# Small products of the fourth mixer's attention in four groups of 32 output rows, and its diagonal by a predicated copy

## The chip, the cores and the metric

The kernel runs on one core of one Trainium2 chip. The metric is the device time in microseconds (us) of one execution. TensorE multiplies matrices out of SBUF into PSUM, VectorE (DVE), ScalarE (ACT) and GpSimd (POOL) do the elementwise work, SyncE (SP) issues the transfers of the weights. The TensorE clock was granted in full (1.00) over the whole profiled execution.

## The reference, cut to what matters

Four layers, each a token mixer and a gated FFN, on 512 tokens of 1024 channels. The change is in the fourth mixer, HGRN2: 8 heads, 128 key channels and 128 value channels per head, a linear recurrence with a gate per key channel:

```
q = proj_q * DK ** -0.5                      # (s, H, DK), H = 8, DK = DV = 128
f = lb + (1 - lb) * sigmoid(proj_f)          # gate of each key channel
k = 1 - f
decay[l, s] = exp(cum[l] - cum[s])           # l >= s, cum = running sum of log f
attn[l, s]  = sum_k q[l, k] * decay[l, s, k] * k[s, k]
o[l] = sum_s attn[l, s] * v[s]  +  (q[l] * exp(cum[l])) @ state
state = exp(total) * state + (k * exp(total - cum)).T @ v
y = rmsnorm(o) * silu(g)
```

Everything is in float32. The result of the recurrence doesn't depend on the length of the chunk in which it is computed.

## The kernel before, in words

**The whole.** Activations lie with channels on the 128 partitions and the 512 tokens along the free axis. Every weight product is made of two: the weights and the activations are split into a big part (float32 rounded, `w_big`, `x_big`) and a small rest (bf16, `w_rest`, `x_rest`). For each panel of 1024 weight words ACT makes the big part (`round_until`, L250), POOL the rest (`weights_gpsimd`, L266, four pieces), and TensorE runs the big products (`in_big`, L295) and the rest's (`in_rest`, L305). Four panels are held at once. Each engine has its own instruction stream in program order; semaphores tie them together. There is no planner at run time: the order of each stream is written by Python.

**The order of the fourth mixer.** `hgrn_events` counts slots. Slot 8h + i brings the half tile `half(h, i)` of the input projection: 4 big and 4 rest products, two slots per tile, the four tiles of a head being the gate, q, i and g in that order. Five slots later (`HG_LEVEL_AT`) come the eight steps of that head's attention, `level(h, n)` with n = 0 to 7, one to a slot; eight more slots later its tail (`tail(h, t)`, t = 0 to 8), spread over slots. So in a slot TensorE does a half tile, then one level of the attention of a head, then a piece of a tail of the head before it. VectorE does the level first and the half tile after it. At the end of the last head early steps of the output projection (`early`) stand where the half tiles stood.

**The attention.** A chunk has 128 tokens and there are four (`NC`). Level n = 0 is the diagonal, l = s. Levels n = 1 to 7 have a block length B of 1, 2, 4, 8, 16, 32, 64 (`LEVELS`): for each pair of neighbouring blocks of B tokens they give the products of the keys of the first block with the queries of the second. `ks` holds the keys, already carried by the decay to the end of their block, `qp` the queries, carried from its beginning. Queries of second blocks make half of a chunk, 64 columns.

- `rows(h, n)` (L1835) makes n = 0 to 5: per chunk one product of all 128 keys (the stationary operand) with the 128 queries (n = 0) or the 64 queries of second blocks (n = 1 to 5). Output partitions are keys, columns are queries. It makes far more than is wanted; the wanted parts are taken by a mask. A float32 product shows in the trace as two weight loads and two matmuls, so four products are "x8". The result goes to PSUM bank 5 (n even or 0) or 6.
- `blocks(h, n)` (L1846) makes n = 6 and 7 (B = 32 and 64): per pair of blocks one product of just B keys with B queries, written to the PSUM partitions of those keys. B = 32 has two products per chunk, in output partitions 0 to 31 and 64 to 95 ("x16", 128*32), B = 64 has one, in 0 to 63 ("x8", 128*64).

VectorE, in `level(h, n)`, waits for the product (`hgrn_level`). For n >= 1 it multiplies the pair decays (L2015), the queries of second blocks (L2016) and the keys of first blocks (L2018) for the next level, then copies the wanted parts of PSUM into `attn` by a mask of whole numbers (L2028, copy_predicated). For n = 0 it multiplies PSUM by the identity into `attn`, all 512 columns (L2033); so everything off the diagonal is zero before the other levels write to it:

```
ident = k.c("ident").unsqueeze(1).to_broadcast([P, NC, P])
dve.tensor_tensor(attn, ps, ident, ALU.mult)
```

TensorE's level n + 1 waits for L2018 of level n (`hgrn_update`); level 0 waits for the keys (L1987) and for q out of PSUM (L1988); and level n waits until the copy of level n - 2 has read its bank (`hgrn_attn`).

**The tail.** t = 0: TensorE transposes i (L1858), ACT copies it out (L1919). t = 1: transposes of the keys (L1864), which wait for that copy, since both use bank 4; ACT copies (L1923). t = 2: chunk states (L1869), DVE folds them (L2041, L2044). t = 3: o from `attn` (L1877) and from the states (L1880); ACT squares (L1927). t = 4: mean (L1885), inverse root on ACT (L553, L556). t = 6: DVE norm (L2049). t = 7: DVE gate (L2054), ACT big part of y (L1935). t = 8: DVE rest of y (L2057). On ACT the L1935 of one head stands in the stream before the L1919 of the next.

**The beginning.** `hgrn_vector` computes the lower bounds of the gates in small operations, each waited for (`Chain`, L1961 to L1967), then waits for the inverse root of the norm (`norm_vector(dve, k, 6)`) and for the masks, and goes on with the first half tile (L1980).

Of the kernel before, what the change touches and what calls it, by code (L numbers as in the profile page):

```python
# [20 lines left out]
ALU = mybir.AluOpType  # L21
# [5 lines left out]
I32 = mybir.dt.int32  # L27

P = 128
# [13 lines left out]
NC = S // P  # L43
# [78 lines left out]
LEVELS = [1, 2, 4, 8, 16, 32, 64]  # L122
# [194 lines left out]
def in_begin(pe, k, job, i):  # L317

    pe.wait_ge(k.s("panel_big"), k.rounds(k.panel0[job] + i))
    pe.wait_ge(k.s("banks_free"), k.free(job, i))  # L320
# [250 lines left out]
def norm_vector(dve, k, c):  # L571
    dve.wait_ge(k.s("rstd"), c + 1)
# [7 lines left out]
def norm_tensor(pe, k, c):  # L580

    if c == 0:
        pe.wait_ge(k.s("params_landed"), 32)
    pe.wait_ge(k.s("sq_summed"), (DT - 1) * (c + 1))
    pe.matmul(k.ps[:, 4, :], k.c("mean"), k.sqsum[:, :], start=True, stop=True
              ).then_inc(k.s("norm_summed"), 1)
# [1146 lines left out]
HG_LEVEL_AT = 5  # L1733
HG_TAIL_AT = HG_LEVEL_AT + 8
HG_TAIL = 9
HG_BLOCKED = 32
HG_LATE = (0, 1, 2, 3, 4, 5, 7, 8, 9)


# [44 lines left out]
def in_halves(t, B):  # L1784

    return t.rearrange("p (n two b) -> p n two b", two=2, b=B)


def hgrn_tensor(pe, k):
    b = HgrnBuffers(k)  # L1790
    job = "hgrn_in"
    chunk = [slice(c * P, (c + 1) * P) for c in range(NC)]

    def half(h, i):
        n, part = 4 * h + i // 2, i % 2
        if part == 0:
            in_begin(pe, k, job, n)
        fresh = 6 if n == 0 else None
        in_big(pe, k, job, n, 4 * part, 4 * part + 4, fresh=fresh)
        if n == 1 and part == 0:  # L1800
            norm_tensor(pe, k, 6)
        pe.wait_ge(k.s("panel_split"), k.split(job, n))
        in_rest(pe, k, job, n, 4 * part, 4 * part + 4, fresh=fresh)

    def early(i, _):
        _, o, k0, k1 = HG_EARLY[i]
        pe.wait_ge(k.s("hgrn_y_split"), k1)
        out_steps(pe, k, "hgrn_out", o, k0, k1, k.y1, k.y2)

    def level(h, n):  # L1810
        if n == 0:
            pe.wait_ge(k.s("hgrn_gates"), 3 * h + 2)
            pe.wait_ge(k.s("banks_free"), k.evicted(job, 4 * h + 1))
        elif n == 1:
            pe.wait_ge(k.s("hgrn_gates"), 3 * h + 3)
        else:
            pe.wait_ge(k.s("hgrn_update"), 21 * h + 3 * (n - 1))
        done = 8 * h + n
        if done >= 2:
            pe.wait_ge(k.s("hgrn_attn"), done - 1)  # L1820
        if n and LEVELS[n - 1] >= HG_BLOCKED:
            mm = blocks(h, n)
        else:
            mm = rows(h, n)
        mm.then_inc(k.s("hgrn_level"), 1)

    def rows(h, n):

        for c in range(NC):
            if n:  # L1830
                out = k.ps[:, 5 + n % 2, c * P // 2:(c + 1) * P // 2]
                rhs = in_halves(b.qp[:, h % 2, chunk[c]], LEVELS[n - 1])[:, :, 1, :]
            else:
                out, rhs = k.ps[:, 5, chunk[c]], b.q[:, h % 2, chunk[c]]
            mm = pe.matmul(out, b.ks[:, h % 2, chunk[c]], rhs, start=True, stop=True)  # L1835
        return mm

    def blocks(h, n):

        B = LEVELS[n - 1]  # L1840
        for c in range(NC):
            for first in range(0, P, 2 * B):
                keys = slice(c * P + first, c * P + first + B)
                queries = slice(c * P + first + B, c * P + first + 2 * B)
                at = c * P // 2 + first // 2
                mm = pe.matmul(k.ps[first:first + B, 5 + n % 2, at:at + B], b.ks[:, h % 2, keys],  # L1846
                               b.qp[:, h % 2, queries], start=True, stop=True)
        return mm

    def tail(h, t):  # L1850
        if t == 0:
            pe.wait_ge(k.s("banks_free"), k.evicted(job, 4 * h + 2))
            if h:
                pe.wait_ge(k.s("hgrn_rstd_log"), h)
            else:
                pe.wait_ge(k.s("rstd_log"), 7)
            for c in range(NC):
                mm = pe.transpose(k.ps[:, 4, chunk[c]], b.i[:, h % 2, chunk[c]], k.c("ident"))  # L1858
            mm.then_inc(k.s("hgrn_turned_i"), 1)
        elif t == 1:  # L1860
            pe.wait_ge(k.s("hgrn_i_t"), h + 1)
            pe.wait_ge(k.s("hgrn_update"), 21 * (h + 1))
            for c in range(NC - 1):
                mm = pe.transpose(k.ps[:, 4, chunk[c]], b.ks[:, h % 2, chunk[c]], k.c("ident"))  # L1864
            mm.then_inc(k.s("hgrn_turned_k"), 1)
        elif t == 2:
            pe.wait_ge(k.s("hgrn_k_end"), h + 1)
            for c in range(NC - 1):
                mm = pe.matmul(k.ps[:, 4, chunk[c]], b.k_end[:, c, :], b.i_t[:, c, :], start=True, stop=True)  # L1869
            mm.then_inc(k.s("hgrn_kv"), 1)  # L1870
        elif t == 3:
            pe.wait_ge(k.s("hgrn_state"), 3 * (h + 1))
            pe.wait_ge(k.s("hgrn_attn"), 8 * (h + 1))
            if h:
                pe.wait_ge(k.s("hgrn_y_split"), h)
            for c in range(NC):
                mm = pe.matmul(k.ps[:, 7, chunk[c]], b.i_t[:, c, :], b.attn[:, h % 2, chunk[c]],  # L1877
                               start=True, stop=c == 0)
                if c:
                    mm = pe.matmul(k.ps[:, 7, chunk[c]], b.state[:, c - 1, :], b.qp[:, h % 2, chunk[c]],  # L1880
                                   start=False, stop=True)
            mm.then_inc(k.s("hgrn_o"), 1)
        elif t == 4:
            pe.wait_ge(k.s("hgrn_sq"), h + 1)
            pe.matmul(k.ps[:, 4, :], k.c("mean"), k.sq[:, h % 2, :], start=True, stop=True  # L1885
                      ).then_inc(k.s("hgrn_sum"), 1)

    do = {"half": half, "level": level, "tail": tail, "early": early}
    for what, h, i in hgrn_events():
        do[what](h, i)  # L1890
# [64 lines left out]
def hgrn_vector(dve, k):  # L1955
    b = HgrnBuffers(k)
# [3 lines left out]
    chain = Chain(dve, k, "hgrn_lb", 4)  # L1960
# [5 lines left out]
    chain(dve.tensor_scalar(b.half_range, b.lb, -0.5, 0.5, ALU.mult, ALU.add))  # L1966
    chain(dve.tensor_scalar(b.middle, b.lb, 0.5, 0.5, ALU.mult, ALU.add))  # L1967
    norm_vector(dve, k, 6)
    dve.wait_ge(k.s("mixer_landed"), 128)

    def half(h, i):
# [28 lines left out]
    def level(h, n):  # L2000
        if n:

            B = LEVELS[n - 1]
            blocks = S // (2 * B)
            pd = b.pd[n - 1].rearrange("p (n two) -> p n two", two=2)
            first, second = pd[:, :, 0], pd[:, :, 1]
            wide = [P, blocks, B]
            qp = in_halves(b.qp[:, h % 2, :], B)[:, :, 1, :]
            ks = in_halves(b.ks[:, h % 2, :], B)[:, :, 0, :]
            dve.wait_ge(k.s("hgrn_level"), 8 * h + n + 1)  # L2010
            if n > 1:
                dve.wait_ge(k.s("hgrn_update"), 21 * h + 3 * (n - 1))
            else:
                dve.wait_ge(k.s("hgrn_gates"), 3 * h + 3)
            dve.tensor_tensor(b.pd[n], first, second, ALU.mult).then_inc(k.s("hgrn_update"), 1)  # L2015
            dve.tensor_tensor(qp, qp, first.unsqueeze(2).to_broadcast(wide), ALU.mult  # L2016
                              ).then_inc(k.s("hgrn_update"), 1)
            dve.tensor_tensor(ks, ks, second.unsqueeze(2).to_broadcast(wide), ALU.mult  # L2018
                              ).then_inc(k.s("hgrn_update"), 1)
            dve.wait_ge(k.s("hgrn_attn"), 8 * h + n)  # L2020
        else:
            dve.wait_ge(k.s("hgrn_level"), 8 * h + 1)
        attn = b.attn[:, h % 2, :].rearrange("p (c l) -> p c l", c=NC)
        if n:
            attn = attn.rearrange("p c (n two b) -> p c n two b", two=2, b=B)[:, :, :, 1, :]
            ps = k.ps[:, 5 + n % 2, 0:S // 2].rearrange("p (c n b) -> p c n b", c=NC, b=B)
            mask = b.masks[:, n - 1, :].rearrange("p (n b) -> p n b", b=B).unsqueeze(1)
            dve.copy_predicated(attn, mask.to_broadcast([P, NC, P // 2 // B, B]), ps  # L2028
                                ).then_inc(k.s("hgrn_attn"), 1)
        else:  # L2030
            ps = k.ps[:, 5, :].rearrange("p (c l) -> p c l", c=NC)
            ident = k.c("ident").unsqueeze(1).to_broadcast([P, NC, P])
            dve.tensor_tensor(attn, ps, ident, ALU.mult).then_inc(k.s("hgrn_attn"), 1)  # L2033

    def tail(h, t):
        y = k.ps[:, 7, :]
# [705 lines left out]
```

## Time and profile before

| | us |
|---|---|
| median of 3 runs | 1795.45 (1795.18 to 1797.73) |
| profiled execution | 1795.28 |
| its span, first to last instruction | 1793.5 |
| TensorE matmuls busy | 1741.7 (97% of the span) |
| VectorE busy | 1157.9 (65%) |
| ScalarE busy | 1128.8 (63%) |
| GpSimd busy | 1229.0 (69%) |
| the chain that ended last, share on TensorE | 73% |
| fourth mixer, first level product to last tail product | 1320.08 to 1525.93 |

The profiled execution took 1.8 us more than its span. Busy time is a union of an engine's instructions; matmuls are pipelined, so a matmul row lasts longer than the time that it takes from its neighbours, and "PE busy" can be near the full span while weight loads set the pace. PEld is TensorE's weight load. "128*32 128x32 f32" is a product of 128 contraction rows into 32 output partitions with a moving operand of 32 columns.

### The profile page before, as it was taken

The page shows a single profiled execution, that of the slowest core. Times are in us where ns is not written, and L with a number is a line of the kernel's source. Part 1 is how long each engine was busy: PE and PEld are TensorE (multiplying, and loading weights), DVE is VectorE, ACT ScalarE, POOL GpSimd, SP SyncE. Part 2 cuts the span into 40 slices and gives each one's busy share as a digit, 9 for nine tenths or more (in the row PEclk, how much of TensorE's full clock was granted, in tenths as well). Part 3 has the DMA queues.
Part 4 walks back from the last instruction along what each step waited for, and adds up shares of the span by engine and source line. Part 5 has one row for each costly group of instructions (what it writes and reads, how often), then busy time and mean ns, then how long its engine had stood idle before and what let it go on. Part 6 is the DMA issues. An engine that isn't in the chain of part 4 may idle for free.

```text
span 1793.5 us, 24675 instructions
## 1 busy us (share of the span) xinstructions
PE 1741.7 (97%) x8466; PEld 1075.6 (60%) x8624; DVE 1157.9 (65%) x1872; ACT 1128.8 (63%) x1581; POOL 1229.0 (69%) x1788
## 2 busy tenths in 40 slices
PE   7989999999999999999999999999999999999999
PEld 3546666655555556666666766666667766566665
DVE  6886777137888755776237857774267787577720
ACT  8887666456887666666464877665444444866641
POOL 7847777876655567778875657777864444577785
PEclk9999999999999999999999999999999999999999
DMA  7333444555223235444443024444432232344443
GB/s 267 106 95 129 147 148 138 161 158 149 83 86 98 88 98 172 144 150 146 153 137 94 25 71 146 153 145 148 154 117 83 71 95 71 98 157 145 144 157 122
DMA packets 65604, 226.41 MB, mean 126 GB/s; under 512 B 8149, under 2 KB 9173, under 8 KB 64981
## 3 DMA queue, kind: packets, MB, share of 16 engines
q1 hardware_dynamic: 64236, 221.88, 38.2%
q10 hardware_dynamic: 1245, 2.95, 0.5%
q8 instruction: 69, 1.13, 0.3%
q14 instruction: 54, 0.44, 0.1%
HBM read 222.51 MB, written 2.10 MB: 125 GB/s over the span
## 4 chain that ended last, share of the span: by engine, by line
PE 73%; DVE 10%; ACT 8%; issue 5%; POOL 2%; DMA 1%; ACTq 0%; SPq 0%; DVEq 0%; POOLq 0%
PE psum L295 21%; PE psum L305 20%; PE psum L337 12%; PE psum L341 11%; PE psum L1835 2%; ACT w_big L250 1%; POOL w_rest L266 1%; DMA y_rest<-in_ssd_tables 1%; DVE psum L1621 1%; PE psum L2235 1%; ACT psum L1468 1%; PE psum L2270 1%; DVE arena L2018 1%; DVE psum L1706 1%; PE psum L2252 1%
## 5 line engine op out<-in xcount | busy, mean ns | idle before, releaser
L266 POOL TENSOR_TENSOR w_rest<-w_panel,w_big 128x256 bf16<-128x256 f32 x1660 | 1165.0, 740 | 480.9 <-ACT w_big L250 480.9
L295 PE MATMUL psum<-x_big,w_big 128*128 128x512 f32 x2248 | 655.7, 424 | 9.3 <-ACT x_big L387 7.2
L305 PE MATMUL psum<-x_rest,w_rest 128*128 128x512 bf16 x2145 | 540.8, 381 | 7.8 <-DVE x_rest L483 1.7
L250 ACT ACTIVATE w_big<-w_panel 128x1024 fp32r<-128x1024 f32 (+1 forms) x415 | 418.4, 1032 | 172.1 <-PE psum L341 93.6
L295 PEld LDWEIGHTS psum<-x_big,w_big 128*128 128x128 f32 x2248 | 415.8, 189 | 135.8 <-issue 27.0
L305 PEld LDWEIGHTS psum<-x_rest,w_rest 128*128 128x128 bf16 x2248 | 188.6, 98 | 283.1 <-issue 102.2
L701 DVE SCALAR_TENSOR_TENSOR psum<-ffn_raw,params,psum 128x512 f32<-128x512 f32 x352 | 264.4, 751 | 7.2 <-ACT psum L655 1.0
L693 DVE TENSOR_TENSOR ffn_raw<-psum,rstd 128x512 f32<-128x512 f32 x176 | 121.2, 691 | 139.2 <-PE psum L305 120.8
L655 ACT ACTIVATE psum<-ffn_raw,params 128x512 f32<-128x512 f32 x176 | 137.4, 782 | 102.1 <-DVE ffn_raw L693 101.8
L337 PE MATMUL psum<-g_big,w_big 128*128 128x512 f32 x704 | 199.4, 423 | 0.0
L547 DVE SCALAR_TENSOR_TENSOR x_resid<-psum,x_resid 128x512 f32<-128x512 f32 x64 | 43.8, 688 | 225.0 <-PE psum L341 202.2
L341 PE MATMUL psum<-g_rest,w_rest 128*128 128x512 bf16 x676 | 165.6, 381 | 1.5
L337 PEld LDWEIGHTS psum<-g_big,w_big 128*128 128x128 f32 x704 | 133.0, 189 | 36.1
L662 ACT ACTIVATE g_big<-psum 128x512 fp32r<-128x512 f32 x88 | 52.6, 597 | 111.1 <-DVE psum L710 111.1
L341 PEld LDWEIGHTS psum<-g_rest,w_rest 128*128 128x128 bf16 x704 | 61.1, 98 | 87.9 <-issue 26.5
L337 PE MATMUL psum<-y_big,w_big 128*128 128x512 f32 x320 | 107.7, 458 | 2.1 <-DVE y_rest L2057 1.1
L483 DVE SCALAR_TENSOR_TENSOR x_rest<-x_big,psum 128x512 bf16<-128x512 f32 x64 | 43.9, 686 | 91.8 <-ACT psum L391 91.8
L341 PE MATMUL psum<-y_rest,w_rest 128*128 128x512 bf16 x298 | 84.2, 383 | 2.7 <-POOL w_rest L266 2.1
L337 PEld LDWEIGHTS psum<-y_big,w_big 128*128 128x128 f32 x320 | 60.2, 191 | 18.7 <-issue 5.2
L710 DVE TENSOR_TENSOR psum<-psum,ffn_silu_out 128x512 f32<-128x512 f32 x88 | 61.5, 699 | 7.0 <-ACT ffn_silu_out L678 4.1
L387 ACT ACTIVATE x_big<-x_resid,shifted_gain 128x512 fp32r<-128x512 f32 x64 | 45.5, 710 | 32.2 <-DVE x_resid L547 31.6
L714 DVE SCALAR_TENSOR_TENSOR g_rest<-g_big,psum 128x512 bf16<-128x512 f32 x88 | 59.8, 680 | 2.7 <-ACT g_big L662 2.7
(262 smaller groups left out, 1789.4 us busy)
## 6 DMA issues: line engine op xcount, KB each, us to landing
w_panel<-in_up SPq DMA_DIRECT2D x176, 512.0 KB, 3.2
w_panel<-in_dn SPq DMA_DIRECT2D x64, 448.0 KB, 3.1
w_panel<-in_ssd_in SPq DMA_DIRECT2D x41, 512.0 KB, 3.6
w_panel<-in_dn SPq DMA_DIRECT2D x32, 512.0 KB, 3.2
w_panel<-in_hgrn_in SPq DMA_DIRECT2D x32, 512.0 KB, 3.6
w_panel<-in_lru_in SPq DMA_DIRECT2D x18, 512.0 KB, 3.3
w_panel<-in_ssd_out SPq DMA_DIRECT2D x16, 512.0 KB, 3.6
w_panel<-in_swa_in SPq DMA_DIRECT2D x12, 512.0 KB, 3.6
```

The costliest lines, as they stand in the source:

```text
L250: act.activation(k.w1[:, slot, 0:words], k.w[:, slot, 0:words], ACT.Copy, scale=(SHIFT - 1) / SHIFT).then_inc(k.s("panel_big"), 1)
L266: rest = pool.tensor_tensor(k.w2[:, slot, a], k.w[:, slot, a], k.w1[:, slot, a].bitcast(F32), ALU.subtract)
L295: pe.matmul(out, k.w1[:, slot, q * m:(q + 1) * m], k.x1[:, q, :], start=q == 0, stop=False)
L305: mm = pe.matmul(out, k.w2[:, slot, q * m:(q + 1) * m], k.x2[:, q, :], start=False, stop=q == DT - 1)
L337: pe.matmul(out, k.w1[:, slot, (q - p0) * P:(q - p0 + 1) * P], y1[:, q, :], start=q == 0, stop=False)
L341: mm = pe.matmul(out, k.w2[:, slot, (q - p0) * P:(q - p0 + 1) * P], y2[:, q, :], start=False, stop=q == kt - 1)
L655: act.activation(out, k.ffn_raw[:, j % 2, half, 2:], ACT.Identity, bias=k.p("ffn_conv_b", j + (l * 2 * FF_T + half * FF_T)), scale=k.p("ff ...
L662: act.activation(k.g1[:, j, :], k.ps[:, lin_bank(j), :], ACT.Copy, scale=1 / SHIFT).then_inc(k.s("ffn_hi"), 1)
L693: dve.tensor_tensor(k.ffn_raw[:, j % 2, half, 2:], k.ps[:, k.bank(job, i), :], k.rstd[:, :], ALU.mult).then_inc(k.s("banks_free"), 1)
L701: dve.scalar_tensor_tensor(out, k.ffn_raw[:, j % 2, half, tap:tap + S], k.p("ffn_conv_w", j + ((l * 3 + tap) * 2 * FF_T + half * FF_T)), o ...
L710: dve.tensor_tensor(out, out, k.ffn_silu[:, j % 2, :], ALU.mult).then_inc(k.s("ffn_gated"), 1)
L714: dve.scalar_tensor_tensor(k.g2[:, j, :], k.g1[:, j, :].bitcast(F32), 1 - SHIFT, k.ps[:, lin_bank(j), :], ALU.mult, ALU.add).then_inc(k.s( ...
```

## The change

`HG_BLOCKED` becomes `HG_BLOCK`, still 32. `blocks` becomes `wide` and is unchanged. `rows` becomes `narrow`: for n = 0 to 5 each chunk has four products instead of one, each of 32 keys with the queries of the same 32 tokens: 32 columns for n = 0, 16 for n = 1 to 5. Product number j of a chunk writes to PSUM partitions 32j to 32j + 31, and to the columns where those queries stood before. The rest of the 128 rows isn't written any more. The diagonal is copied by copy_predicated with the identity, read as whole numbers, as the mask, so `attn` keeps what it held off the diagonal; it is set to zero once, by a memset of both buffers (1024 columns), behind the wait for the norm at the beginning of the mixer, and waited for.

```
-        if n and LEVELS[n - 1] >= HG_BLOCKED:
-            mm = blocks(h, n)
-        else:
-            mm = rows(h, n)
-        mm.then_inc(k.s("hgrn_level"), 1)
+        (wide if n and LEVELS[n - 1] >= HG_BLOCK else narrow)(h, n).then_inc(k.s("hgrn_level"), 1)
 
-    def rows(h, n):
+    def narrow(h, n):
         for c in range(NC):
-            if n:
-                out = k.ps[:, 5 + n % 2, c * P // 2:(c + 1) * P // 2]
-                rhs = in_halves(b.qp[:, h % 2, chunk[c]], LEVELS[n - 1])[:, :, 1, :]
-            else:
-                out, rhs = k.ps[:, 5, chunk[c]], b.q[:, h % 2, chunk[c]]
-            mm = pe.matmul(out, b.ks[:, h % 2, chunk[c]], rhs, start=True, stop=True)
+            for first in range(0, P, HG_BLOCK):
+                keys = slice(c * P + first, c * P + first + HG_BLOCK)
+                if n:
+                    at, size = c * P // 2 + first // 2, HG_BLOCK // 2
+                    rhs = in_halves(b.qp[:, h % 2, keys], LEVELS[n - 1])[:, :, 1, :]
+                else:
+                    at, size, rhs = c * P + first, HG_BLOCK, b.q[:, h % 2, keys]
+                mm = pe.matmul(k.ps[first:first + HG_BLOCK, 5 + n % 2, at:at + size], b.ks[:, h % 2, keys], rhs,
+                               start=True, stop=True)
         return mm
...
     norm_vector(dve, k, 6)
+    chain(dve.memset(b.attn, 0.0))
     dve.wait_ge(k.s("mixer_landed"), 128)
...
         else:
+            dve.wait_ge(k.s("hgrn_lb"), 12)
             dve.wait_ge(k.s("hgrn_level"), 8 * h + 1)
...
-            ident = k.c("ident").unsqueeze(1).to_broadcast([P, NC, P])
-            dve.tensor_tensor(attn, ps, ident, ALU.mult).then_inc(k.s("hgrn_attn"), 1)
+            ident = k.c("ident").bitcast(I32).unsqueeze(1).to_broadcast([P, NC, P])
+            dve.copy_predicated(attn, ident, ps).then_inc(k.s("hgrn_attn"), 1)
```

## Rows read from the trace of the kernel before

**Rows 1.** The page's first part: busy us, share of the span, instructions.
```profile
PE 1741.7 (97%) x8466; PEld 1075.6 (60%) x8624; DVE 1157.9 (65%) x1872; ACT 1128.8 (63%) x1581; POOL 1229.0 (69%) x1788
```

**Rows 2.** Busy time by stretches of one head; the first line names the columns.
```profile
core 0: us, PE busy (x) PEld busy (x) DVE busy (x) ACT busy (x) POOL busy (x), PEclk, DMA share, GB/s
1386.91:1412.57 25.66, 25.12 (x163) 17.96 (x166) 19.80 (x42) 12.39 (x16) 12.50 (x16) 1.00 0.29 83
...
1489.57:1515.70 26.13, 24.23 (x172) 16.88 (x173) 19.77 (x45) 16.09 (x19) 12.49 (x16) 1.00 0.28 88
```

**Rows 3.** Timeline of TensorE: start us, us, what, [idle before <-releaser].
```profile
1378.90 0.68 PE L1877 MATMUL psum<-arena 128*128 128x128 f32 x4
...
1385.03 1.04 PE L305 MATMUL psum<-x_rest,w_rest 128*128 128x512 bf16 x3
1385.91 1.00 PE L1835 MATMUL psum<-arena 128*128 128x64 f32 x8
1386.72 1.17 PE L295 MATMUL psum<-x_big,w_big 128*128 128x512 f32 x4
1387.73 1.04 PE L305 MATMUL psum<-x_rest,w_rest 128*128 128x512 bf16 x4
1388.70 0.45 PE L1846 MATMUL psum<-arena 128*32 128x32 f32 x16
1389.07 1.19 PE L295 MATMUL psum<-x_big,w_big 128*128 128x512 f32 x4
1390.11 1.04 PE L305 MATMUL psum<-x_rest,w_rest 128*128 128x512 bf16 x4
```

**Rows 4.** Groups of instructions by form: busy us, mean ns | idle before.
```profile
L1835 PE MATMUL psum<-arena 128*128 128x64 f32 x320 | 40.4, 269 | 1.6 <-DVE arena L2018 1.6
...
L1846 PE MATMUL psum<-arena 128*32 128x32 f32 x128 | 3.6, 199 | 0.0
```

**Rows 5.** Timeline of TensorE in the second mixer, two groups of 64 output rows.
```profile
448.62 1.10 PE L1372 MATMUL psum<-arena 128*64 128x128 f32 x16
```

**Rows 6.** Timeline of VectorE in a head of the fourth mixer.
```profile
1375.72 0.29 DVE L2015 TENSOR_TENSOR arena<-arena 128x128 f32<-128x128 f32 x1 [1.29 <-PE psum L1835]
...
1376.60 0.73 DVE L2028 COPY_PREDICATED arena<-arena,psum 128x256 f32<-128x256 int32 x1
...
1378.08 0.73 DVE L2044 SCALAR_TENSOR_TENSOR arena<-arena,psum 128x128 f32<-128x128 f32 x2
...
1386.94 0.17 DVE L2015 TENSOR_TENSOR arena<-arena 128x16 f32<-128x16 f32 x1 [0.28 <-PE psum L1835]
...
1389.19 0.69 DVE L2015 TENSOR_TENSOR arena<-arena 128x8 f32<-128x8 f32 x1 [0.61 <-PE psum L1846]
...
1391.01 0.43 DVE L2028 COPY_PREDICATED arena<-arena,psum 128x256 f32<-128x256 int32 x1
...
1395.11 0.68 DVE L2033 TENSOR_TENSOR arena<-psum,consts 128x512 f32<-128x512 f32 x1
```

**Rows 7.** The chain of waits, in order of time: start us, us, what.
```profile
1397.02 0.60 ACT y_big L1935
1397.62 0.50 ACT arena L1919
...
1398.16 0.55 PE psum L1864 x3
```

**Rows 8.** The mixer's beginning: the two timelines, and the group of the longest memset.
```profile
1316.72 0.69 DVE L1980 TENSOR_TENSOR arena<-psum,rstd 128x512 f32<-128x512 f32 x1 [0.97 <-ACT rstd L556]
1319.11 0.68 DVE L1988 SCALAR_TENSOR_TENSOR arena<-psum,rstd 128x512 f32<-128x512 f32 x1
1320.08 1.05 PE L1835 MATMUL psum<-arena 128*128 128x128 f32 x8
L2556 DVE MEMSET rstd<- 128x512 f32 x1 | 0.5, 485 | 0.9 <-PEq L2732 0.9
```

**Rows 9.** Timeline of TensorE in the last head, fifth narrow level (n = 5).
```profile
1513.24 1.10 PE L1835 MATMUL psum<-arena 128*128 128x64 f32 x8 [0.65 <-DVE arena L2018]
```

More of the change, by code:

```diff
@@ L1735 @@
 HG_TAIL = 9
-HG_BLOCKED = 32
+HG_BLOCK = 32
 HG_LATE = (0, 1, 2, 3, 4, 5, 7, 8, 9)
@@ L1820, in level, with wide @@
             pe.wait_ge(k.s("hgrn_attn"), done - 1)
-        if n and LEVELS[n - 1] >= HG_BLOCKED:
-            mm = blocks(h, n)
-        else:
-            mm = rows(h, n)
-        mm.then_inc(k.s("hgrn_level"), 1)
-    def rows(h, n):
-        for c in range(NC):
-            if n:
-                out = k.ps[:, 5 + n % 2, c * P // 2:(c + 1) * P // 2]
-                rhs = in_halves(b.qp[:, h % 2, chunk[c]], LEVELS[n - 1])[:, :, 1, :]
-            else:
-                out, rhs = k.ps[:, 5, chunk[c]], b.q[:, h % 2, chunk[c]]
-            mm = pe.matmul(out, b.ks[:, h % 2, chunk[c]], rhs, start=True, stop=True)
+        (wide if n and LEVELS[n - 1] >= HG_BLOCK else narrow)(h, n).then_inc(k.s("hgrn_level"), 1)
+    def narrow(h, n):
+        for c in range(NC):
+            for first in range(0, P, HG_BLOCK):
[7 more added lines that the diff above has]
+                               start=True, stop=True)
         return mm
-    def blocks(h, n):
+    def wide(h, n):
         B = LEVELS[n - 1]
```

## The prediction

> **What bounds the kernel now.** First the page's busy times: TensorE is at 97%, the next engine at 69% [rows 1]. That says where to look, not what a change in one stage is worth. So second the stretches of the fourth mixer. One head takes 25.66 us, and the four windows beside it are as long; matmuls are busy for 25.12 of them, VectorE for 19.80, ACT and POOL for half [rows 2]. Third TensorE's timeline: from one L305 group to the next, with half a tile and one narrow level between, 2.70 us pass (1385.03 to 1387.73); with half a tile and the level of B = 32 between, 2.38 (1387.73 to 1390.11) [rows 3]. All else in these two slots is the same work.
>
> Fourth VectorE: in most slots it is idle until a product is done (1.29, 2.49, 0.28, 0.61 us) [rows 6]. But between 1389.19 and 1397.02 it never is, and the chain of waits goes on from there to ACT's y (0.60), to the copy L1919 and to TensorE's L1864 at 1398.16 [rows 7]. So a head has two parts. From L1864 to the B = 32 level TensorE sets the pace (16.2 us: 25.66 less the other part). From the B = 32 level (1388.70) to L1864 (1398.16) it is VectorE and ACT, 9.46 us [rows 3, 7]. Of the narrow levels, n = 2 to 5 lie in the first part, n = 0 and 1 in the second.
>
> **The narrow levels.** Now 8 pairs of load and matmul, 128 columns loaded, 64 moved. A group lasts 1.00 us and one of its matmuls 0.269 [rows 3, 4], so they start (1.00 - 0.27)/7 = 0.104 us apart. The diagonal, 128 columns moved, has (1.05 - 0.27)/7 = 0.111 [rows 8]. So the load sets the pace, and a load of 32 columns is worth something only if the more numerous products overlap.
>
> The nearest row is B = 32: 16 matmuls of 32 rows in two groups of output rows, (0.45 - 0.20)/15 = 0.0166 us apart [rows 3, 4]. If the two groups work beside each other, each has a matmul every 0.033. With two groups of 64 rows in the second mixer the interval is (1.10 - 0.27)/15 = 0.055, half of the diagonal's 0.111 at the same 128 moved columns [rows 5, 8]. So two groups do overlap, in loads and in streams. New: 32 matmuls in four groups, each with 32 loaded columns and 16 moved (32 for the diagonal). The bounds: all four overlap, 8 rounds as at B = 32, the same 0.25 us from first to last; only two overlap, 0.0166 x 31 = 0.51; none gains from a small product, 0.104 x 31 = 3.2; from below nothing, eight times 0.0166 (0.13), were the rounds of 16 moved columns twice as short. I take all four, plus 0.02 for two more starts in the last round: nothing in the two rows shows a part that the groups share. A slot then takes 2.38 + 0.02 = 2.40 instead of 2.70: **0.30 us less of TensorE per narrow level**. The drain from full products to grouped ones and back is inside the 2.38.
>
> A rule that speaks against the change: the Trainium skill (TensorE: Matmul & The Clock Gate, "Wait — 56ns, not 53.3ns?") says that matmul starts never come closer than about 25 ns, however small they are. If that held over all groups together, 32 matmuls would take an estimated 0.78 us and a slot 2.90. The B = 32 row disagrees: 16.6 ns. As a floor of one group it is kept by this trace.
>
> **When the product is done.** VectorE began its L2015 1.03 us after the narrow level's first matmul (1385.91 to 1386.94), and 0.49 after B = 32's (1388.70 to 1389.19), idle before both [rows 3, 6]. The grouped level starts 0.97 after the L305 group before it, the other 0.88. So VectorE gets a narrow level 1.03 - 0.49 - 0.09 - 0.02 = 0.43 us earlier.
>
> **A steady head.** From L1864 on: n = 2 is done 0.43 earlier, and VectorE, idle 1.29 before it, starts 0.43 earlier. Its work up to the states, L2044, ends at 1378.81, and L1877, which needs them, starts at 1378.90 [rows 3, 6]. TensorE could be there 2 x 0.30 = 0.60 earlier, the states only 0.43: 0.17 becomes a wait. Then n = 4 and n = 5 give 0.30 each; VectorE's 2.49 and 0.28 of idle time cover this, and its last idle 0.61 before B = 32's L2015 says that it isn't the bound there. Sum 0.43 + 0.60 = **1.0 us**. The second part stays 9.46: n = 0 and n = 1 make TensorE 0.60 earlier at L1864, which waits all of it out. Five such heads: 5.0.
>
> **The others.** From the first head's B = 32 to the second's, no y of a head before holds up L1919, so all six levels count, less the 0.17: 6 x 0.30 - 0.17 = 1.6. In the last head, where early output products leave TensorE idle, VectorE and TensorE take turns (n = 5 waits 0.65 for L2018 [rows 9]), and n = 2, 4 and 5 give their 0.43 in full: 1.3. After its B = 32 nothing changes: tail work on VectorE and ACT.
>
> **The memset.** It stands behind the wait for the norm's root, and L1980 starts as soon as that comes (idle 0.97) [rows 8], so nothing hides it on VectorE. 512 columns take 0.485 [rows 8]; 1024 between that and 0.97, I take 0.95 with its wait. Behind it are the whole first head's gates; level 0 waits for L1988, which ends at 1319.79, and starts at 1320.08 [rows 8]: slack about 0.25. So n = 0 starts 0.70 later. It and n = 1 give 0.30 + 0.43 = 0.73 back, and VectorE meets n = 1 when it did. From there n = 2 to 5 of the first head give 0.30 + 0.30 + 0.43 + 0.30 = 1.3 up to B = 32.
>
> **The diagonal's copy.** L2033 took 0.68 for 512 columns, in VectorE's unbroken part. A copy_predicated of 256 took 0.43, and 0.73 at B = 1 and 2, with runs of one and two elements [rows 6]. For 512 that bounds it by 0.43 and 2 x 0.73 = 1.46. The identity has runs of 128, so I go by the 0.43: 0.72, 0.04 more in seven heads: 0.3. Its new wait for the memset is long over. The two waits queue nothing new behind them.
>
> **Sum.** 1.3 + 1.6 + 5.0 + 1.3 = 9.2, less 0.3: 8.9. The profiled execution took 1795.28 (span 1793.5 and 1.8 around it), 0.17 under the median: 1795.28 - 8.9 = 1786.4, and for the median **1786.5 us**.
>
> **Rivals.**
> - *Partial.* The four groups overlap but share something (issue of twice the instructions, the reads), or VectorE's second part grows: an L2015 of 8 columns took 0.69 and one of 16 took 0.17 [rows 6], so collisions cost it 0.5 a time, and a shorter first part moves them. With half the gain of the main case, or one more collision per steady head: 4.5 to 6.5 less, 1789 to 1791, middle 1790. For it: VectorE holds 9.46 of each head. Against: B = 32's level already starts its products in such a rhythm.
> - *Two at a time.* 0.51 from first to last, 0.26 more than B = 32: a slot takes 2.64, 0.06 less than now, and the product is done 0.19 earlier. Steady head 4 x 0.06 = 0.24, five 1.2; the second 0.4; the last 0.6; the first pays 0.70 for the memset and gets some 0.6 back; the copy costs 0.3. In all 1.8: 1793.6. For it: no row has more than two groups.
> - *Slower: one floor per matmul.* If a matmul of four rotating groups costs 25 ns or more in a common step, a slot takes 2.38 + 0.53 = 2.91, 0.21 more than now: 4 x 0.21 in each steady head, 1.2 in the second, 1.5 with the memset in the first, 0.6 in the last and 0.3 for the copy: 7.8, or 1803; at 31 ns about 1813. It decides from (0.25 + 0.32)/32 = 17.7 ns per matmul on. For it: B = 32 is at 16.6, near that, and could be held by issue rather than by its groups. Against: 64-row groups halve too.
>
> **Chances.** Main case 0.60 (1784.5 to 1789), partial 0.17, two at a time 0.12, slower floor 0.08, still faster than the main case (VectorE's part shrinks too) 0.03. The range from 1783.5 to 1794 holds nearly all of the first three; it leaves out the floor and a rest. About 0.2% (3.6 us) is what a measurement here can tell from no change. Faster by more: main, most of partial, 0.76. Within: two at a time and a rest, 0.15. Slower: 0.09.
>
> **What would show it.** In the profile after: the narrow level as x32 of 128*32, 0.45 to 0.50 us long, in a slot of 2.40 (0.7 long: two at a time; 1.0: the floor). Steady heads of 24.6 to 24.7 us. L1864's wait for L1919 longer by 0.6, a new wait of L1877 for L2044. A MEMSET of 0.9 ahead of L1980. L2028's new neighbour for n = 0 at 0.72. The part from B = 32 to L1864 still at 9.5. The prediction is wrong if matmuls of four groups start more than 9 ns apart on average, or if that part moves by more than half a microsecond.

## The result, and the profile after

The changed kernel takes 1783.59 us (median of 4 runs, 1782.28 to 1784.42) where the kernel before took 1795.5: a ratio of 0.9932, 95% interval 0.9919 to 0.9944. That is 12 us less; I had forecast 9. The profiled execution took 1783.92 us, 11.4 less than its counterpart, with a span of 1782.0. The clock was granted in full in every profile read here; one of the twelve executions of `before_bursts` took 2201 us at a granted clock of 0.75, and its ratio leaves that one out.

The page's first part, after. TensorE's share is unchanged; DVE is 4.5 us less busy [rows 1].

```profile
PE 1734.2 (97%) x9776; PEld 1044.7 (59%) x9776; DVE 1153.4 (65%) x1873; ACT 1128.9 (63%) x1581; POOL 1230.5 (69%) x1788
```

Two steady heads, each from one B = 32 level to the next, as windows (columns as in [rows 2]). Before, every such head was 25.66 or 25.67 us long; now there are two lengths.

```profile
1360.30:1384.34 24.04, 23.19 (x311) 14.11 (x310) 18.23 (x42) 13.03 (x17) 12.83 (x17) 1.00 0.27 88
1384.34:1408.78 24.44, 23.19 (x310) 14.11 (x309) 19.19 (x42) 11.75 (x15) 11.87 (x16) 1.00 0.26 89
```

TensorE's timeline in the second of them (compare [rows 3]). L1833 is the narrow product, L1845 the wide one, L1863 the transposes of the keys, L1876 the products with `attn`.

```profile
1389.33 0.46 PE L1833 MATMUL psum<-arena 128*32 128x32 f32 x32
...
1392.10 0.45 PE L1833 MATMUL psum<-arena 128*32 128x16 f32 x32
1393.63 0.55 PE L1863 MATMUL psum<-consts,arena 128*128 128x128 f32 x3 [1.08 <-ACT arena L1918]
...
1398.96 0.44 PE L1833 MATMUL psum<-arena 128*32 128x16 f32 x32
1399.58 0.71 PE L1876 MATMUL psum<-arena 128*128 128x128 f32 x4 [0.17 <-DVE arena L2045]
...
1405.42 1.04 PE L305 MATMUL psum<-x_rest,w_rest 128*128 128x512 bf16 x4
1406.38 0.45 PE L1833 MATMUL psum<-arena 128*32 128x16 f32 x32
1406.76 1.21 PE L295 MATMUL psum<-x_big,w_big 128*128 128x512 f32 x4
1407.81 1.04 PE L305 MATMUL psum<-x_rest,w_rest 128*128 128x512 bf16 x4
```

What to see: 32 matmuls in 0.45 us, with 32 moved columns as with 16. From L305 to L305 the slot takes 2.39 us (1405.42 to 1407.81), where it took 2.70. L1876 has the new wait of 0.17 for the states. L1863, the transposes of the keys (L1864 before), waits 1.08 for ScalarE's copy, and 0.68 in the head with 24.04; before it was 0.36:

```profile
1398.16 0.55 PE L1864 MATMUL psum<-consts,arena 128*128 128x128 f32 x3 [0.36 <-ACT arena L1919]
```

VectorE in its unbroken part, first in the head with 24.04, then in the head with 24.44 (compare [rows 6]):

```profile
1360.79 0.38 DVE L2015 TENSOR_TENSOR arena<-arena 128x8 f32<-128x8 f32 x1 [0.53 <-PE psum L1845]
...
1364.84 0.68 DVE L1992 TENSOR_TENSOR arena<-arena 128x512 f32<-128x512 f32 x1
...
1366.11 0.74 DVE L2034 COPY_PREDICATED arena<-consts,psum 128x512 f32<-128x512 int32 x1
```

```profile
1384.83 0.57 DVE L2015 TENSOR_TENSOR arena<-arena 128x8 f32<-128x8 f32 x1 [0.73 <-PE psum L1845]
...
1389.07 0.90 DVE L1992 TENSOR_TENSOR arena<-arena 128x512 f32<-128x512 f32 x1
...
1390.55 0.73 DVE L2034 COPY_PREDICATED arena<-consts,psum 128x512 f32<-128x512 int32 x1
```

Before, that L2015 took 0.69 [rows 6], and L1992 took 0.97. GpSimd in the same two heads (each x4 is a burst of four pieces, one panel):

```profile
1360.41 3.44 POOL L266 TENSOR_TENSOR w_rest<-w_panel,w_big 128x256 bf16<-128x256 f32 x4 [2.90 <-ACT w_big L250]
1365.30 2.90 POOL L266 TENSOR_TENSOR w_rest<-w_panel,w_big 128x256 bf16<-128x256 f32 x4 [1.46 <-ACT w_big L250]
...
1383.79 3.40 POOL L266 TENSOR_TENSOR w_rest<-w_panel,w_big 128x256 bf16<-128x256 f32 x4 [2.03 <-ACT w_big L250]
1388.69 3.27 POOL L266 TENSOR_TENSOR w_rest<-w_panel,w_big 128x256 bf16<-128x256 f32 x4 [1.50 <-ACT w_big L250]
```

The second burst begins 0.46 us after L1992 in the first head and 0.38 before it in the second; L1992 takes 0.68 and 0.90. In the kernel before it began 0.31 before L1992:

```profile
1393.25 3.26 POOL L266 TENSOR_TENSOR w_rest<-w_panel,w_big 128x256 bf16<-128x256 f32 x4 [1.57 <-ACT w_big L250]
1393.56 0.97 DVE L1992 TENSOR_TENSOR arena<-arena 128x512 f32<-128x512 f32 x1
```

That it is the piece which VectorE waits for shows in the ends: the L2015 of 8 columns ends 0.02 us after a piece of the first burst ends, in all three heads (1361.16 and 1361.14, 1385.40 and 1385.38, before 1389.88 and 1389.86).

The mixer's beginning (compare [rows 8]): the memset, and L1980 right behind it.

```profile
1317.14 0.91 DVE L1968 MEMSET arena<- 128x1024 f32 x1 [1.23 <-PE psum L305]
1318.09 0.69 DVE L1980 TENSOR_TENSOR arena<-psum,rstd 128x512 f32<-128x512 f32 x1
```

Where the time came from, by the places that the prediction used. Each row is a difference of two starts in the timelines, in us. "VectorE's part" goes from a B = 32 level to the key transposes, "TensorE's part" from these to the next B = 32.

| stretch | before | after | measured | forecast |
|---|---|---|---|---|
| first small operation to first B = 32 | 25.12 | 23.81 | -1.31 | -1.3 |
| first head to second: VectorE's part | 9.06 | 8.48 | -0.58 | -0.6 |
| TensorE's part, first | 16.15 | 15.14 | -1.01 | -1.0 |
| TensorE's part, five heads, each | 16.20 | 15.14 | -1.06 | -1.0 |
| VectorE's part, six heads, mean | 9.46 | 9.10 | -0.36 | +0.04 |
| last TensorE's part | 14.45 | 13.29 | -1.16 | -1.3 |
| last B = 32 to first residual add | 19.31 | 19.33 | +0.02 | 0 |
| the mixer in all | 221.88 | 210.35 | -11.5 | -8.9 |

The six single values of VectorE's part after the change are 8.90, 9.29, 8.89, 9.32, 9.29 and 8.91.

### The profile page after: what moved, and what is told of

Read it like the earlier page. It is cut to its first block, busy times and chain, and to the rows that moved or that the text cites. A ratio compares the mean times of both kernels' runs of the same rounds, so it can differ in the third digit from the quotient of the medians.

```text
span 1782.0 us, 27146 instructions
## 1 busy us (share of the span) xinstructions
PE 1734.2 (97%) x9776; PEld 1044.7 (59%) x9776; DVE 1153.4 (65%) x1873; ACT 1128.9 (63%) x1581; POOL 1230.5 (69%) x1788
## 3 DMA queue, kind: packets, MB, share of 16 engines
q1 hardware_dynamic: 64236, 221.88, 38.6%
## 4 chain that ended last, share of the span: by engine, by line
PE 74%; DVE 12%; ACT 8%; issue 4%; DMA 1%; POOL 1%; SPq 0%; ACTq 0%; DVEq 0%; POOLq 0%
PE psum L295 22%; PE psum L305 21%; PE psum L337 12%; PE psum L341 11%; ACT w_big L250 1%; DMA y_rest<-in_ssd_tables 1%; DVE psum L1621 1%; DVE arena L2018 1%; PE psum L2236 1%; ACT psum L1468 1%; DVE arena L2016 1%; PE psum L2271 1%; PE psum L1833 1%; DVE psum L1706 1%; ACT L1501 1%
## 5 line engine op out<-in xcount | busy, mean ns | idle before, releaser
L305 PE MATMUL psum<-x_rest,w_rest 128*128 128x512 bf16 x2248 | 555.8, 382 | 1.7 <-DVE x_rest L483 1.7
L305 PEld LDWEIGHTS psum<-x_rest,w_rest 128*128 128x128 bf16 x2248 | 188.6, 98 | 283.3 <-issue 102.8
L341 PE MATMUL psum<-g_rest,w_rest 128*128 128x512 bf16 x704 | 170.0, 381 | 0.0
L341 PE MATMUL psum<-y_rest,w_rest 128*128 128x512 bf16 x320 | 90.1, 383 | 1.8 <-POOL w_rest L266 1.8
```

The lines of the kernel that those rows point to most:

```text
L305: mm = pe.matmul(out, k.w2[:, slot, q * m:(q + 1) * m], k.x2[:, q, :], start=False, stop=q == DT - 1)
L341: mm = pe.matmul(out, k.w2[:, slot, (q - p0) * P:(q - p0 + 1) * P], y2[:, q, :], start=False, stop=q == kt - 1)
```

## The experiments

Times are medians of whole executions, and the ratios are to the kernel before (1795.4 to 1795.5 each time). "Mixer" is the stretch of the table's last line, in the one profiled execution of each kernel. It is the better measure for tenths of a microsecond: the start of the mixer, behind code that is the same in all, lay between 1311.4 and 1313.0 in the profiles.

**1. Which part of the change gave it.** `levels_only`: the diagonal as before.

```
-            for first in range(0, P, HG_BLOCK):
+            if not n:
+                mm = pe.matmul(k.ps[:, 5, chunk[c]], b.ks[:, h % 2, chunk[c]], b.q[:, h % 2, chunk[c]],
+                               start=True, stop=True)
+                continue
+            for first in range(0, P, HG_BLOCK):
...
-    chain(dve.memset(b.attn, 0.0))
...
-            dve.wait_ge(k.s("hgrn_lb"), 12)
...
-            ident = k.c("ident").bitcast(I32).unsqueeze(1).to_broadcast([P, NC, P])
-            dve.copy_predicated(attn, ident, ps).then_inc(k.s("hgrn_attn"), 1)
+            ident = k.c("ident").unsqueeze(1).to_broadcast([P, NC, P])
+            dve.tensor_tensor(attn, ps, ident, ALU.mult).then_inc(k.s("hgrn_attn"), 1)
```

> Only levels n = 1 to 5 as 32-row products; the diagonal is a full 128 x 128 product with the multiply by the identity, no memset, no predicated copy of the diagonal. Theory (the products give 0.30 us each to TensorE, the part from the B = 32 level to the transposes of the keys is VectorE's and is 8.9 to 9.3 us after the change against 9.46 before because GpSimd's bursts meet other instructions of VectorE): five of the six levels save their time, the sixth was swallowed anyway, the first head loses no memset (0.7 to 0.9 us), the second loses 0.3: 1783.0 to 1784.0 us, where the changed kernel has 1783.6. Rival (the narrow diagonal and its copy themselves shorten VectorE's part, and with it came the 2.5 us above my forecast): the part stays at 9.46 us in this kernel and the time is 1785.5 or more.

Measured: 1783.92 us (ratio 0.9933, 0.9921 to 0.9946), mixer 210.28. VectorE's part is 9.06 in four heads and 9.27 in two. As the theory had it: the part is shorter without the narrow diagonal too, and the diagonal brings nothing in sum. The first stretch is 0.50 shorter without the memset (23.31), and the first head's way to the transposes 0.35 longer (8.83, not 8.48).

`diagonal_only`: the other way round, n = 1 to 5 as before.

```
+            if n:
+                out = k.ps[:, 5 + n % 2, c * P // 2:(c + 1) * P // 2]
+                rhs = in_halves(b.qp[:, h % 2, chunk[c]], LEVELS[n - 1])[:, :, 1, :]
+                mm = pe.matmul(out, b.ks[:, h % 2, chunk[c]], rhs, start=True, stop=True)
+                continue
             for first in range(0, P, HG_BLOCK):
```

> Only the diagonal as 32-row products, with the memset and the predicated copy; levels n = 1 to 5 as before. Theory: the memset costs 0.7 to 0.9 us at the start of the mixer, the first and the second head get 0.3 to 0.4 back, in the steady heads the 0.30 us ends in the wait of the key transposes for the copy on ScalarE, the copy costs 0.04 each: 1795.5 to 1796.3 us against 1795.5 before. Rival (the diagonal brought part of the gain): 0.3 us per head or more, 1793.1 or less.

Measured: 1796.39 (ratio 1.0004, 0.9995 to 1.0013), which can't be told from no change. Its mixer is 222.75, 0.9 longer than before: the first stretch 1.07 longer for the memset, the first head 0.37 shorter, and VectorE's part 9.48 to 9.50, 0.02 to 0.04 more, as the longer copy would make it. The diagonal alone brings nothing.

**2. Do the groups overlap, or does TensorE look ahead?** `group_order`: same products, four in a row to one group.

```
-        for c in range(NC):
-            for first in range(0, P, HG_BLOCK):
+        for first in range(0, P, HG_BLOCK):
+            for c in range(NC):
```

> The changed kernel with the two loops of a narrow level swapped: four products in a row go to the same group of 32 output rows, then four to the next. Same products, same results. Theory A (a group's products follow each other 31 ns apart as in B = 32, and TensorE starts its products in program order): they run one at a time except where the group changes, 32 matmuls take about 0.9 to 1.0 us instead of 0.26, VectorE gets each level 0.7 later, the time is 1805 to 1815 us. Theory B (TensorE looks some ten matmuls ahead and starts any group that is free): the same 0.26 us and the time of the changed kernel. Between them, if it looks only a few ahead: 0.5 to 0.8 us.

Measured: 1797.12 us (ratio 1.0009, 1.0 to 1.0018): the whole gain is gone. TensorE's timeline of this kernel:

```profile
1387.03 0.89 PE L1833 MATMUL psum<-arena 128*32 128x16 f32 x32
1387.85 1.21 PE L295 MATMUL psum<-x_big,w_big 128*128 128x512 f32 x4
```

0.89 us instead of 0.45: the 32 starts span 0.70 instead of 0.26. The single starts of this row show why. Each group of output rows has eight matmuls, 31 to 32 ns apart but for the 52 to 53 ns behind its first one. The next group's first one starts 6 ns after the fifth of the eight (at 153, 306 and 460 ns), while three are left; so two groups run side by side for three matmuls, and otherwise one runs alone. Read so, the starts follow the program order with a look ahead of a few matmuls, the case between my two theories (0.5 to 0.8 us). The order of the loops is worth 13.5 us, more than the change itself. Theory A's price of 21 to 31 us was too high: it had no look ahead. In a steady head TensorE's part is 16.65, 1.5 more than in the changed kernel, and VectorE's is 9.26.

**3. What the memset and the copy cost.** `multiply`: narrow products for all levels, the diagonal multiplied by the identity over all rows.

```
-    chain(dve.memset(b.attn, 0.0))
...
-            dve.wait_ge(k.s("hgrn_lb"), 12)
...
-            ident = k.c("ident").bitcast(I32).unsqueeze(1).to_broadcast([P, NC, P])
-            dve.copy_predicated(attn, ident, ps).then_inc(k.s("hgrn_attn"), 1)
+            ident = k.c("ident").unsqueeze(1).to_broadcast([P, NC, P])
+            dve.tensor_tensor(attn, ps, ident, ALU.mult).then_inc(k.s("hgrn_attn"), 1)
```

> All six levels narrow as in the change, but the diagonal is multiplied by the identity over all 128 rows as before (rows that the narrow product no longer writes hold finite numbers of earlier products, times zero), so neither memset nor predicated copy. It measures those two by themselves. Theory: the memset (0.91 us in the trace) is on the path and gives back 0.7 to 0.9, the copy (0.74 us against 0.68) gives 0.04 in seven heads: 1782.3 to 1782.9 us. Rival (both are hidden): 1783.6. Other rival (the longer copy shifts the collisions of VectorE with GpSimd, and the 2.5 us hang on it): 1785 or more.

Measured: 1781.01 us (ratio 0.992, 0.9906 to 0.9933), mixer 209.56, 0.8 less than the changed kernel: 0.50 before the first B = 32, the rest in VectorE's part (8.86 to 8.87 or 9.26 to 9.27). VectorE's part alternates as in the changed kernel, so neither the memset nor the copy makes it do so. The medians are 2.6 us apart, more than the theory had; of the 1.70 us between the two profiled executions 0.83 lie ahead of the mixer, in code that is the same, so only 0.8 us are the edit's.

`memset_early`: the memset ahead of the wait.

```
+    chain(dve.memset(b.attn, 0.0))
     norm_vector(dve, k, 6)
-    chain(dve.memset(b.attn, 0.0))
```

> The changed kernel with the memset ahead of the wait for the norm's root, where VectorE is idle for 1.23 us. Theory: it is hidden in full, and the stretch from the first of the small operations to the first B = 32 level falls from 23.81 us to 23.3, the value of the kernel without a memset: 1783.0 us; what the kernel with the multiply has beyond it (mixer 209.56 us) is the predicated copy of the diagonal. Rival (the memset costs its whole 0.91): 22.9 and 1782.6.

Measured: 1780.95 us (ratio 0.9917, 0.9905 to 0.993), mixer 208.13. The first stretch is 22.87 us, 0.94 less than in the changed kernel, and VectorE's part is 8.90 in all six heads. In this kernel the memset lies ahead of L1980 in idle time:

```profile
1314.33 0.17 DVE L1966 TENSOR_SCALAR arena<-arena 128x8 f32<-128x8 f32 x1
1314.78 0.91 DVE L1967 MEMSET arena<- 128x1024 f32 x1 [0.28 <-DVE arena L1966]
1315.72 0.69 DVE L1980 TENSOR_TENSOR arena<-psum,rstd 128x512 f32<-128x512 f32 x1
```

So the rival was right on the first stretch: placed as in the change, the memset costs its whole 0.91 us, and placed here it costs nothing there. Its time is 1.7 us below the rival's too: VectorE's part is 8.90 in all six heads and not in three, 1.2 us together, which I hadn't counted and at which nothing in the edit aims. `multiply` without any memset has a longer first stretch (23.31), so something else in it is worth 0.4 us as well: three instructions of VectorE from the first L2015 on take 0.95, 0.94 and 0.94 us there, and 0.48, 0.96 and 0.94 here and in the changed kernel. Against a kernel with no memset at all the change therefore lost only 0.50 there.

**4. Who sets VectorE's part.** Without GpSimd's work in this mixer; `before_no_rest` and `after_no_rest` leave out all but 8 words of each panel's rest, so their mixer's numbers are not the reference's.

```
+    tiny = PANELS[n][0] == "hgrn_in"
-    for at in range(0, words, PIECE):
-        a = slice(at, min(at + PIECE, words))
+    for at in range(0, PIECE if tiny else words, PIECE):
+        a = slice(at, at + 8 if tiny else min(at + PIECE, words))
```

> The kernel before, with GpSimd's work in the fourth mixer left out: for its 32 input panels it makes 8 of the 1024 words of each row of the rest, so the numbers of that mixer are wrong and GpSimd meets VectorE no more. Theory (the part of a head from the B = 32 level to the key transposes, 9.46 us, is VectorE's only because GpSimd's bursts stretch its L2015, L2018, L1987 and L1992 by 1.9 us together): VectorE's chain falls to about 7.5 us and TensorE's own work is next: the part becomes 8.9 us, the kernel takes 1791.5 to 1792.5. Rival (GpSimd doesn't matter for that part): 9.4 to 9.5 us, 1795.5.

> The changed kernel with the same work of GpSimd left out (wrong numbers in that mixer). Theory: the part from B = 32 to the key transposes is TensorE's, 8.3 us, that is 0.6 less than in the kernel before without the rest, since now n = 0 and n = 1 count as well; the other part stays at 15.1; 1778.3 to 1779.5 us, about 13 us from its counterpart, where the change gave 11.9. Rival (the part shrank from 9.46 to 8.9 and 9.3 for a reason that isn't GpSimd): the part stays at 8.9 to 9.3 and the time at 1783.

Measured: 1792.05 (ratio 0.998, 0.997 to 0.9989) and 1780.61 (0.9918, 0.9905 to 0.9932). VectorE's part: 9.06 in five heads of six before (9.46 with GpSimd's work), 8.69 in five of six after. In the sixth GpSimd works in full again, on the panels of the next projection, and the part is 9.60 and 10.03. In `before_no_rest` TensorE leads up to n = 0, and VectorE waits 0.44 for it; then VectorE's three instructions and ScalarE's two set the end of the 9.06. TensorE's own time would be about 8.9, as I had put it: `before_act_order` (experiment 5) has 8.95. For `after_no_rest` I was wrong by 0.4 (8.3 expected), and the time is 1.1 us above my range: TensorE leads up to the product of B = 64, for which VectorE waits 0.50, and from there VectorE's instructions and ScalarE's two are a chain that ends at 8.69 even undisturbed, with the key transposes waiting 0.47 for it.

The same work, at another time: `before_bursts` and `after_bursts`.

```
+            round_ahead(act, k, job, 4 * h)
             act.wait_ge(k.s("banks_free"), k.evicted(job, 4 * h))
             act.activation(b.f, b.f, ACT.Tanh, scale=0.5).then_inc(k.s("hgrn_tanh"), 1)
-            round_ahead(act, k, job, 4 * h)
         elif i == 4:
+            act.wait_ge(k.s("hgrn_gates"), 3 * h + 3)
             round_ahead(act, k, job, 4 * h + 1)
```

> The kernel before with GpSimd's two bursts near the part from B = 32 to the key transposes moved: ScalarE rounds the first of a head's panels ahead of the tanh instead of behind it, and the second only when VectorE's L1992 is done. GpSimd has as much work as before. Theory (the part's 9.46 us are set by VectorE's L2015, L2018, L1987 and L1992 waiting for GpSimd's current piece): with no piece beside them the part falls to TensorE's own 9.06, as without GpSimd's work, the other part may grow by up to 0.2 where the bursts now lie: 1792 to 1793.5 us. Rival (GpSimd's total work counts, not when): 9.46 and 1795.5.

> The changed kernel with the same two moves. Theory: the parts of 8.9 and 9.3 us become equal, at 8.7, the value without GpSimd's work; 6 x 0.4 = 2.4 us: 1781 to 1782.5. Rival: 8.9 and 9.3 still alternate, 1783.6; or the first burst, now earlier, delays VectorE at n = 4 and 5 and gives the gain back.

Measured: 1795.21 (ratio 0.9997, 0.9988 to 1.0006) and 1782.61 (0.9926, 0.9914 to 0.9938). VectorE's part went exactly where the theory had it: 9.46 to 9.06 in the one, 8.90 and 9.29 to 8.71 in all six heads of the other. VectorE in the first of the two (the edit moves lines by one):

```profile
1390.27 0.15 DVE L2016 TENSOR_TENSOR arena<-arena 128x8 f32<-128x8 f32 x1
...
1391.35 0.41 DVE L1988 TENSOR_SCALAR arena<-arena 128x512 f32<-128x512 f32 x1
...
1392.71 0.16 DVE L2016 TENSOR_TENSOR arena<-arena 128x4 f32<-128x4 f32 x1 [0.35 <-PE psum L1846]
...
1393.80 0.68 DVE L1993 TENSOR_TENSOR arena<-arena 128x512 f32<-128x512 f32 x1
...
1395.60 0.69 DVE L2034 TENSOR_TENSOR arena<-psum,consts 128x512 f32<-128x512 f32 x1 [0.46 <-PE psum L1835]
```

Its L2016 of 8 columns, that is L2015 of the kernel before, takes 0.15 and not 0.69 [rows 6], and VectorE waits for TensorE again, at n = 0 as in `before_no_rest`. But the bursts, now in TensorE's part, lengthened that from 16.20 to 16.45 in the kernel before; in the changed one it went from 15.14 to 15.84 in the first head and to 15.22 in the others. The first stretch became 0.5 and 0.6 longer. Both times therefore lie above my ranges: of 2.4 us in VectorE's part only 0.4 and 0.7 are left in the mixer (221.49 and 209.68).

**5. Where n = 0 and n = 1 went.** `before_act_order` and `after_act_order`: ScalarE copies the transposed i ahead of the big part of y of the head before.

```
+    ev = [e for e in hgrn_events() if e[0] in do]
+    for n in range(1, len(ev)):
+        if ev[n][0] == "tail" and ev[n][2] == 0 and ev[n - 1] == ("tail", ev[n][1] - 1, 7):
+            ev[n - 1], ev[n] = ev[n], ev[n - 1]
...
```

> The kernel before, with two instructions of ScalarE swapped in each head: the copy of the transposed i of a head ahead of the big part of y of the head before it, so the key transposes no longer wait for VectorE's L2054. Theory: the wait of 0.5 us in each of six heads goes, the part is 8.9 to 9.0 us, 1792.0 to 1793.0 us. Rival (VectorE's next products are late by as much): 1795.5.

> The changed kernel with the same swap. Theory (what n = 0 and n = 1 give TensorE ends in the wait of the key transposes, 0.75 to 1.2 us a head in its trace): the part falls from 8.9 and 9.3 to 8.3 or 8.4 in all heads, the rest stays; six heads of 0.8 us: 1778 to 1779.5 us. Rival (VectorE holds TensorE at the next place, n = 2 or the states): half of it or less, 1781 to 1783.6.

Measured: 1790.62 (ratio 0.9973, 0.9963 to 0.9984) and 1775.99 (0.9892, 0.9879 to 0.9906). VectorE's part: 8.95 and 8.15 in all six heads. Their difference of 0.80 is what n = 0, n = 1 and 0.06 less to the product of B = 64 are worth to TensorE there; in the changed kernel it ended in L1863's wait. Both times lie below my ranges, by 1.4 and 2.0 us: in the last head the swap brings the transposes 1.5 us and the first residual add 1.3 us nearer to B = 32, which I hadn't counted. TensorE in `after_act_order`:

```profile
1390.52 0.45 PE L1833 MATMUL psum<-arena 128*32 128x16 f32 x32
1390.90 0.55 PE L1863 MATMUL psum<-consts,arena 128*128 128x128 f32 x3
```

**6. All that paid.** `multiply_act_states`: the multiply, ScalarE's swap, and VectorE's chunk states ahead of g.

```
...
+        if ev[n][0] == "tail" and ev[n][2] == 2 and ev[n - 1][0] == "half":
+            ev[n - 1], ev[n] = ev[n], ev[n - 1]
...
```

> All that paid, together: narrow products for n = 0 to 5, the diagonal by the multiply (no memset, no predicated copy), ScalarE's swap, and VectorE folds the chunk states (L2041, L2044) ahead of g (L1998), so that TensorE's L1877 needn't wait. Theory: the swap's kernel had 1776.0; the multiply gives 0.5 at the start, its copy is no longer on the path; the states give the 0.24 us by which L1877 waited in seven heads, 1.7: 1773.5 to 1774.2 us. Rival (VectorE's g, now later, holds up ScalarE's silu and with it a panel): 1775.5 or more.

Measured: 1774.17 us (ratio 0.9879, 0.9867 to 0.9892), mixer 201.44: 1.2% less than the kernel before, 9.4 us less than the changed one, and in my range. TensorE's part fell from 15.12 to 14.89, and L1876 follows its level without a wait:

```profile
1395.13 0.45 PE L1833 MATMUL psum<-arena 128*32 128x16 f32 x32
1395.50 0.71 PE L1876 MATMUL psum<-arena 128*128 128x128 f32 x4
```

## Why the prediction was right and wrong

The measured 1783.59 us lies at the fast end of my range, which began at 1783.5.

**The narrow levels: right.** "All four overlap, 8 rounds as at B = 32" gave 0.27 from first to last and a slot of 2.40; it is 0.26 and 2.39. "Two at a time" (0.51) and "one floor per matmul" fell. What I didn't see is that this hangs on the order of the products, which experiment 2 shows. The mean interval over all groups is 0.263/31, 8.5 ns. So the floor of about 25 ns that the Trainium skill states (TensorE: Matmul & The Clock Gate, "Wait — 56ns, not 53.3ns?") does not hold over all groups together; within one group, at 31 to 32 ns in `group_order`, the traces agree with it.

**When the product is done, and TensorE's part: right.** -1.06 against -1.0 a head, with the wait of 0.17 for the states where I put it. The 0.06 in five heads are 0.3 us of the gap between forecast and result.

**"The second part stays 9.46": this step failed.** It became 9.10 on average in six heads, and with the 0.04 that I had added for the copy this is 2.4 of the 2.6 us by which the mixer's gain of 11.5 was mis-sized (8.9). The mechanism that I named (VectorE's instructions without a break, then ScalarE, then the transposes) was right, also that n = 0 and n = 1 end in a wait there (experiment 5). But I took the length of that chain as given, though my own rows showed an L2015 of 8 columns at 0.69 beside one of 16 at 0.17, and so a chain whose length depends on where GpSimd's bursts fall. I used it against the change ("one more collision"), and gave the other way, "VectorE's part shrinks too", a chance of 0.03; that is the rival that came. By my own sign, a move of the part by more than half a microsecond, it is borderline: 0.36 on average, but 0.55 to 0.57 in three of the six heads. In the changed kernel the bursts fall better: L2015 takes 0.38 or 0.57 instead of 0.69, and L1992 0.68 in the better heads. That collisions made the 9.46, and make the difference of 8.9 and 9.3, is shown by the two pairs of experiment 4: same kernel, GpSimd's work away or moved, 9.06 and 8.7 in every head in which GpSimd stayed out of the way. That the shorter TensorE's part is what moved the bursts against VectorE is my reading of the timelines; no run isolates it. That it fell our way, and how far, is luck: `levels_only` and `multiply` have 9.1 on average, and a memset moved by a few lines made it 8.9 in every head.

**The memset: right in kind, too small, and made good by luck.** From the first small operation, n = 0 starts 1.06 us later and not 0.70: the memset itself begins 0.26 later than L1980 did, and level 0 can follow L1988 by 0.15, so of the slack of 0.25 only some 0.15 was there. n = 2 then starts 0.37 later, where I had put 0. The way from n = 2 to B = 32 gave 1.68 and not 1.3: three of its four slots gave 0.37 to 0.55 and not 0.30 (n = 5 waits there for L2018, as in the last head). The two errors cancel, and the stretch came out at -1.31.

**The copy:** 0.73 to 0.75 against the 0.72 taken.

**The last head:** TensorE's part gave 1.16 where I had 1.3. VectorE's part ahead of it gave 0.55, which is counted above.

**A sum that doesn't come out:** the slow rival at 31 ns. With its own terms (a slot 0.39 longer) it comes to about 1809 and not 1813. Nothing hangs on it.

## What to carry to other kernels

Small products paid here when they rotated over the groups of output rows, one product to each group in turn; four in a row to the same group lost all of it. A stretch that one engine fills without a break isn't a constant: compare its instructions with others of the same shape, and if they are longer, the stretch can move by the difference, either way, with any change that shifts the other engine. And where a gain ends in a wait, look at the order of the engine that is waited for: two instructions swapped on ScalarE gave 7.6 us here (7.2 of them in the mixer), for no cost.

## What the runs showed of the hardware that I had not expected

- 32 float32 matmuls of 32 x 16 and of 32 x 32 columns take the same time, 0.26 us from first to last start in four rotating groups, 0.70 with four products in a row to one group.
- VectorE's instructions with both operands in SBUF wait for GpSimd's running piece, up to 0.6 us and however short they are: 8 columns took 0.16 undisturbed and up to 0.70, 512 columns 0.68 and up to 1.25. L1987, with one operand in SBUF, took 0.41 to 0.42 undisturbed and 0.61 to 0.62 beside a burst. copy_predicated from PSUM wasn't touched: 0.73 to 0.75 for 512 columns in the changed kernel, and as much in `after_no_rest`.
- Kernels that differ only in the fourth mixer reached it up to 1.5 us apart.
